# Retention of 512 tokens per head, computed in two chunks of 256 instead of one of 512

**Trace summary.** How to read it: one execution, slowest core, us unless ns; L and a number is a source line. 1 busy time by engine, 2 the same in 40 slices (tenths; PEclk the granted TensorE clock), 3 DMA queues, 4 the chain that set the end, 5 groups by cost and what they waited for, 6 DMA issues and landing times.

```text
span 3199.7 us, 51673 instructions; the slowest of 8 cores (3162.1 to 3199.7 us)
## 1 busy us (share of the span) xinstructions
PE 3010.7 (94%) x16008; PEld 1416.0 (44%) x16008; DVE 1639.6 (51%) x3246; ACT 1021.2 (32%) x1817; POOL 927.6 (29%) x1075
## 2 busy tenths in 40 slices
PE   4899999979999999999999999999999999999987
PEld 2344444434444444444444444444444444444443
DVE  3555562166626635465364635556354644557255
ACT  3322231154422334232441325222251325322141
POOL 1111125336145315222341314313242214213132
PEclk9779999999999999999999999999999999999999
DMA  9467666738675454434444464444444344444433
GB/s 212 87 146 148 172 132 156 169 88 206 150 218 189 135 175 146 152 124 173 139 158 148 130 213 156 158 134 171 144 153 152 125 166 148 155 132 152 145 119 119
DMA packets 140568, 487.47 MB, mean 152 GB/s; under 512 B 17808, under 2 KB 18320, under 8 KB 139280
## 3 DMA queue, kind: packets, MB, share of 16 engines
q1 hardware_dynamic: 116032, 401.64, 37.7%
q0 software_dynamic: 22544, 82.06, 13.9%
q10 hardware_dynamic: 1728, 0.46, 0.1%
HBM read 466.87 MB, written 79.09 MB: 171 GB/s over the span
## 4 chain that ended last, share of the span: by engine, by line
PE 78%; DVE 7%; DMA 5%; issue 3%; ACT 3%; POOL 2%; SPq 0%; DVEq 0%; POOLq 0%; ACTq 0%
PE ps L1066 17%; PE ps L1090 8%; PE ps L954 7%; PE ps L963 7%; PE ps L938 7%; PE ps L1043 6%; PE ps L1029 6%; PE ps L1021 5%; PE ps L1036 3%; PE ps L1055 3%; DMA wbf<-ring 2%; DVE tmp L1456 2%; PE ps L990 2%; DMA ring<-wpan 2%; PE ps L1003 1%
## 5 line engine op out<-in xcount | busy, mean ns | idle before, releaser
L1066 PE MATMUL ps<-hT,ring 128*128 128x512 bf16 (+1 forms) x2816 | 613.6, 380 | 8.9 <-ACT hT L1151 6.4
L1066 PEld LDWEIGHTS ps<-hT,ring 128*128 128x128 bf16 x2816 | 275.2, 98 | 335.0 <-issue 16.7
L1021 PE MATMUL ps<-hT,ring 128*128 128x512 bf16 x1536 | 347.5, 385 | 26.2 <-ACT onb L1203 20.1
L1502 DVE SCALAR_TENSOR_TENSOR tmp<-ps,fwt,tmp 128x511 f32<-128x511 f32 x352 | 263.0, 748 | 202.1 <-POOL tmp L1683 144.6
L1467 DVE TENSOR_TENSOR tmp<-tmp,ps 128x512 f32<-128x512 f32 x128 | 88.2, 689 | 417.3 <-PE ps L1036 211.2
L1090 PE MATMUL ps<-ring,gbuf 128*128 128x512 bf16 x1144 | 250.7, 379 | 2.2 <-DVE side L1290 1.1
L938 PE MATMUL ps<-hT,ring 128*128 128x512 bf16 x1024 | 237.9, 393 | 11.3 <-DVE mv L1271 7.5
L1021 PEld LDWEIGHTS ps<-hT,ring 128*128 128x128 bf16 x1536 | 150.0, 99 | 210.3 <-issue 42.7
L1029 PE MATMUL ps<-hT,ring 128*128 128x512 bf16 x1024 | 233.1, 381 | 3.8 <-DMA ring<-wbf 3.8
L954 PE MATMUL ps<-ring,hT 128*128 128x512 bf16 x1024 | 232.2, 386 | 3.0 <-DVE tr L1382 2.2
L963 PE MATMUL ps<-hT,ring 128*128 128x512 bf16 x1024 | 231.7, 385 | 0.0
(11 more groups left out here) (207 smaller groups left out, 4247.8 us busy)
## 6 DMA issues: line engine op xcount, KB each, us to landing
ring<-wbf SPq DMA_DIRECT2D x576, 512.0 KB, 3.7
ring<-wpan POOLq DMA_DIRECT2D x94, 512.0 KB, 7.9
wbf<-ring SPq DMA_DIRECT2D x94, 512.0 KB, 8.7
yp<-xa POOLq DMA_DIRECT2D x30, 512.0 KB, 3.6
xa<-xp SPq DMA_DIRECT2D x28, 512.0 KB, 10.0
ring<-wmod POOLq DMA_DIRECT2D x24, 512.0 KB, 10.2
rs_o<-S_p SPq DMA_DIRECT2D x16, 512.0 KB, 6.2
seqrow<-grow SPq DMA_DIRECT2D x6, 1024.0 KB, 7.5
```

The lines of the kernel that those rows point to most:

```text
L1021: i = t.matmul(ps[:, 0:T], lhsT=wk[:, kc * 256 + off:kc * 256 + off + 128], rhs=h[:, kc, 0:T], start=kc == 0, stop=kc == 7)
L1066: i = t.matmul(ps[:, t0:T], lhsT=wf[:, kc * 256 + off:kc * 256 + off + 128], rhs=h[:, kc, t0:T], start=kc == 0, stop=kc == 7)
L1502: v.scalar_tensor_tensor(out=y[:, o + 2 - k:o + L], in0=fa[:, o:o + L - 2 + k], scalar=fwt[:, f, k:k + 1], in1=y[:, o + 2 - k:o + L], op0= ...
```

**Timings so far.**

| | before |
|---|---|
| time, median of 2 runs | 3198.41 us (3192.37 to 3204.46) |
| profiled execution: time; span of the slowest core | 3201.26 us; 3199.7 us |
| spans of the 8 cores | 3162.1 to 3199.7 us |
| granted TensorE clock, by core | 0.975 to 0.983 |
| TensorE (PE) busy | 3010.7 us, 94% |
| VectorE (DVE) busy | 1639.6 us, 51% |
| ScalarE (ACT) busy | 1021.2 us, 32% |
| GpSimd (POOL) busy | 927.6 us, 29% |
| PE's part in the chain that ended last | 78% |

**Task.**

```python
def _retention_block(q, k, v, state, log_g):
    L = q.shape[1]
    idx = jnp.arange(L, dtype=jnp.float32)
    diff = idx[:, None] - idx[None, :]
    decay = jnp.where(diff >= 0.0, jnp.exp(log_g[:, None, None] * jnp.maximum(diff, 0.0)), 0.0)
    scores = jnp.einsum("bqhd,bkhd->bhqk", q, k) * decay[None]
    inner = jnp.einsum("bhqk,bkhe->bqhe", scores, v)
    q_dec = jnp.exp(log_g[None, :] * (idx[:, None] + 1.0))
    cross = jnp.einsum("bqhd,bhde->bqhe", q, state) * q_dec[None, :, :, None]
    k_dec = jnp.exp(log_g[None, :] * (L - 1.0 - idx[:, None]))
    new_state = (jnp.exp(log_g * L)[None, :, None, None] * state
                 + jnp.einsum("bkhd,bkhe->bhde", k * k_dec[None, :, :, None], v))
    return inner + cross, new_state
```

**Modification.** The 512 tokens are taken as two chunks of 256. Scores are computed within a chunk alone (key block 0 against queries 0 to 255, block 1 against its own 128, the same in the second chunk), two score blocks to a bank. R2 becomes two parts, (a, 0) and (a, 1). Part 0 first sums the keys and values of chunk 0 into two banks that are held, then computes the outputs of the first two blocks. From the two banks the middle state is made in `Sbf[:, 1]`: by VectorE as S + kv/gL, or by ScalarE as kv/gL where the state is zero. Part 1 computes the last two blocks from their scores and the middle state, then adds chunk 1's keys and values to the same two banks and lets them go. Statistics, roots and normalisation run per chunk. `Sbf` holds the incoming state in slot 0 for every head (before: slot a % 2). The decay of a score's key is now one per-partition scalar, and the mask is the same for all heads.

```diff
     def score(self, rb):
-        return rb if self.smp else [0, 4, 7, 9][rb]
+        return rb if self.smp else [0, 2, 3, 5][rb]
+    def keys_seen(self, rb):
+        return (self.n, 0) if self.smp else ((256, 0), (128, 256))[rb % 2]
+    def part(self, a):
+        return (a, 0, range(len(self.rb))) if self.smp else (a[0], a[1], range(2 * a[1], 2 * a[1] + 2))
...
-    order = [("R2", P, 0), ("ON", P, 0), ("V", P, 2), ("R1", P, 1), ("END", before, 0), ("OT", P, 0), ("Q", P, 2), ("QR", P, 2), ("SG", P, 2)]
+    order = [("R2", P, (0, 0)), ("ON", P, (0, 0)), ("R2", P, (0, 1)), ("ON", P, (0, 1)), ("V", P, 2), ("R1", P, 1), ("END", before, 0), ("OT", P, 0), ("Q", P, 2), ("QR", P, 2), ("SG", P, 2)]
...
+        def mid_ready(P, a):
+            return (act_done, act.at("mid", P.idx, a)) if P.zero else (dve_done, dve.at("mid", P.idx, a))
...
+            def keys_and_values(P, a, si, c, rbs):
+                t.wait_ge(dve_done, dve.at("ktok", P.idx, a, rbs[-1]))
+                if c:
+                    t.wait_ge(*mid_ready(P, a))
+                for e in range(2):
+                    ps = bank("kv", P.idx, a, si, e) if c else open_bank("kv", P.idx, a, si, e, hold=not P.smp)
+                    for rb in rbs:
+                        i = t.matmul(ps[:, :], lhsT=ktv(P, rb)[:, e * 128:(e + 1) * 128], rhs=vv(P, a, rb),
+                                     start=rb == rbs[0] and c == 0, stop=rb == rbs[-1], skip_group_check=c == 1)
+                    i.then_inc(pe_done, pe.step(("kv0" if c == 0 and not P.smp else "kv", P.idx, a, si, e)))
...
                 elif kind == "R2":
-                    t.wait_ge(act_done, act.at("v", p, a, len(P.rb) - 1))
-                    if not P.zero:
+                    a, c, rbs = P.part(a)
+                    t.wait_ge(act_done, act.at("v", p, a, rbs[-1]))
+                    if not P.smp and c == 0:
+                        keys_and_values(P, a, 0, 0, rbs)
+                    if not P.zero and c == 0:
                         t.wait_ge(act_done, act.at("Sbf", p, a, len(P.segs) - 1))
-                    for rb, (si, ib, t0, slot) in enumerate(P.rb):
+                    for rb in rbs:
+                        si, ib, t0, slot = P.rb[rb]
                         ps = open_bank("o", p, a, rb)
                         t.wait_ge(dve_done, dve.at("smT", p, a, rb))
-                        for jb in range(ib + 1):
+                        first_jb = 2 * c
+                        for jb in range(first_jb, ib + 1):
                             i = t.matmul(ps[:n, :], lhsT=smv(P, P.score(rb - ib + jb) + ib - jb), rhs=vv(P, a, rb - ib + jb),
-                                         start=jb == 0, stop=P.zero and jb == ib)
-                        if not P.zero:
+                                         start=jb == first_jb, stop=P.zero and c == 0 and jb == ib)
+                        if c:
+                            t.wait_ge(*mid_ready(P, a))
+                        if c or not P.zero:
                             for e in range(2):
-                                i = t.matmul(ps[:n, :], lhsT=qkv(P, a, 0, e)[:, t0:t0 + n], rhs=Sbf[:, si if P.smp else a % 2, e, :],
+                                i = t.matmul(ps[:n, :], lhsT=qkv(P, a, 0, e)[:, t0:t0 + n], rhs=Sbf[:, si if P.smp else c, e, :],
                                              start=False, stop=e == 1)
...
+                    elif c:
+                        keys_and_values(P, a, 0, 1, rbs)
                         for e in range(2):
+                            banks.let_go(("kv", p, a, 0, e))
...
+                elif kind == "R2" and P.zero and a[1] == 0:
+                    a, c, rbs = P.part(a)
...
+                    for e in range(2):
+                        s.wait_ge(pe_done, pe.at("kv0", p, a, 0, e))
+                        s.activation(out=Sbf[:, 1, e, :], in_=bank("kv", p, a, 0, e)[:, :], func=AF.Copy, scale=float(1.0 / P.gL[a])) \
+                            .then_inc(act_done, act.step(("mid", p, a)))
...
-                        v.scalar_tensor_tensor(out=smv(P, sc0), in0=ps[:n, 0:n], scalar=float(GAMMA[a] ** (-128.0 * ib)),
-                                               in1=maskt[:n, a, 0:n], op0=ALU.mult, op1=ALU.mult) \
-                            .then_inc(dve_done, dve.step(("free", "sc", p, a, rb), ("smT", p, a, rb)))
-                        later = P.segs[si][1] // n - 1 - ib
-                        if later:
-                            v.tensor_scalar(out=smT[:, sc0 + 1:sc0 + 1 + later, :],
...
+                        out = smv(P, sc0) if P.smp else smT[:].rearrange("p b t -> p (b t)")[:, sc0 * 128:sc0 * 128 + w]
+                        v.scalar_tensor_tensor(out=out, in0=ps[:n, c0:c0 + w], scalar=offt[:n, a, ib:ib + 1], in1=maskt[:n, 0:w],
+                                               op0=ALU.mult, op1=ALU.mult) \
...
+                    if c == 0 and not P.zero and not P.smp:
+                        v.wait_ge(act_done, act.at("Sbf", p, a, 0))
...
+                        for e in range(2):
+                            v.wait_ge(pe_done, pe.at("kv0", p, a, 0, e))
+                            v.scalar_tensor_tensor(out=Sbf[:, 1, e, :], in0=bank("kv", p, a, 0, e)[:, :], scalar=float(1.0 / P.gL[a]),
+                                                   in1=Sv(P, a, 0)[:, e, :], op0=ALU.mult, op1=ALU.add).then_inc(dve_done, dve.step(("mid", p, a)))
```

More of the change, by code:

```diff
@@ L435, in xnb_turns @@
             heads = (P.idx, a)
-        elif kind == "ON" and not P.smp:
-            rows_done[(P.idx, a)] = order[-1]
+        elif kind == "ON" and not P.smp and a[1] == 0:
+            rows_done[(P.idx, a[0])] = order[-1]
     return turn, order, heads_done, rows_done
@@ L968, in tensor_program @@
                     for rb, (si, ib, t0, slot) in enumerate(P.rb):
-                        end = P.segs[si][0] + P.segs[si][1]
-                        ps = open_bank("sc", p, a, rb)
+                        w, c0 = P.keys_seen(rb)
+                        if c0 == 0:
+                            ps = open_bank("sc", p, a, rb)
                         for e in range(2):
-                            i = t.matmul(ps[:n, 0:end - t0], lhsT=qkv(P, a, 1, e)[:, t0:t0 + n], rhs=qkv(P, a, 0, e)[:, t0:end],
+                            i = t.matmul(ps[:n, c0:c0 + w], lhsT=qkv(P, a, 1, e)[:, t0:t0 + n], rhs=qkv(P, a, 0, e)[:, t0:t0 + w],
                                          start=e == 0, stop=e == 1)
@@ L996, in tensor_program @@
                         i.then_inc(pe_done, pe.step(("o", p, a, rb)))
-                    t.wait_ge(dve_done, dve.at("ktok", p, a, len(P.rb) - 1))
-                    for si in range(len(P.segs)):
-                        rbs = [rb for rb, x in enumerate(P.rb) if x[0] == si]
-                        for e in range(2):
[L1001 to L1005, removed]
+                    if P.smp:
+                        for si in range(len(P.segs)):
+                            keys_and_values(P, a, si, 0, [si])
+                    elif c:
+                        keys_and_values(P, a, 0, 1, rbs)
+                        for e in range(2):
+                            banks.let_go(("kv", p, a, 0, e))
@@ L1181, in scalar_program @@
                                 s.wait_ge(pe_done, pe.at("o", p, a - 1, si))
+                            if si:
+                                s.wait_ge(pe_done, pe.at("o", 0, a, 3))
                         else:
@@ L1186, in scalar_program @@
                                 s.wait_ge(dve_done, dve.at("S", p - 1, a, 0, 1))
[L1187 to L1188 removed]
+                            if a:
+                                s.wait_ge(pe_done, pe.at("o", p, a - 1, 1))
                             elif p == 2:
@@ L1191, in scalar_program @@
                             else:
-                                s.wait_ge(pe_done, pe.at("o", p - 1, a + 2, 3))
-                        s.copy(out=Sbf[:, si if P.smp else a % 2, :, :], in_=Sv(P, a, si)).then_inc(act_done, act.step(("Sbf", p, a, si)))
+                                s.wait_ge(pe_done, pe.at("o", p - 1, 3, 1))
+                        s.copy(out=Sbf[:, si if P.smp else 0, :, :], in_=Sv(P, a, si)).then_inc(act_done, act.step(("Sbf", p, a, si)))
+                elif kind == "R2" and P.zero and a[1] == 0:
+                    a, c, rbs = P.part(a)
+                    if p == 1:
+                        s.wait_ge(pe_done, pe.at("o", 8, a, 1))
+                    elif a:
+                        s.wait_ge(pe_done, pe.at("o", 1, a - 1, 3))
+                    for e in range(2):
+                        s.wait_ge(pe_done, pe.at("kv0", p, a, 0, e))
+                        s.activation(out=Sbf[:, 1, e, :], in_=bank("kv", p, a, 0, e)[:, :], func=AF.Copy, scale=float(1.0 / P.gL[a])) \
+                            .then_inc(act_done, act.step(("mid", p, a)))
                 elif kind == "ON":
-                    s.wait_ge(pool_done, pool.at("rsH", p, a))
+                    a, c, rbs = P.part(a)
```

(49 more changed lines are left out.)

27 lines of the change are left out of this document (15 added, 12 removed).

**Outcome.** Change in run time: -0.85%.

The changed kernel takes 0.9915 of the time of before, with a 95% interval of 0.9893 to 0.9938: 27 us less, between 20 and 34. In some executions the four cores of a die are granted a lower clock over the whole span (0.83 in one of 3615.6 us), and the ratios here leave these out, while the medians of all runs, 3181.5 us against 3201.79, do not.

A forecast was written before the change was run, and what follows sets the result against it. TensorE was taken to set the pace in the retention stages, with a new wait for VectorE's middle state. Six later passes at 2 us gave 12 us, the first period say 2: 3186 us, range 3160 to 3214.

The forecast's parts named there:

- The first period gains its 3.5 us at most, less what ScalarE's middle state makes it wait: First period: smaller score products gain at most 3.5 us; less TensorE's wait for ScalarE's middle state, say 2 us.
- About 35 us less TensorE work: Retention stages: fewer score and value product columns, 24 x 1.30 + 8 x 0.44, about 35 us less TensorE work.
- The fourth head waits about 6 us for the middle state, in place of the 3.3 us bank wait: Later pass, fourth head: VectorE's conv backlog holds TensorE about 6 us, replacing the 3.3 us output-bank wait; head 0.5 us slower.
- The first three heads: Later pass: TensorE waits for VectorE's middle state some 0.4, 0 and 1 us in the first, second and third head.
- The lighter score eviction: Later pass, fourth head: less score eviction shrinks VectorE's conv backlog by about 1 us.
- A later pass gains 2 us: Each later pass: heads give 0.9 + 1.3 + 0.3 - 0.5 = 2 us; six passes 12 us.
- The forecast's strongest way to the slower side: Fourth head: bank wait stays and the new wait adds, about +7 us each pass instead of +0.5, giving 3225 us.

**Why the prediction was right in its range and short in its size.**

The prediction gave 3186 us, some 16 us less than the time of before here, within 2% of it; measured were 27 us less.

**The main cause of the measured outcome** is that TensorE waits less for PSUM banks in the first period, where two prompt passes and the samples are interleaved. The stretch from the start to the end of its retention and conv tasks fell from 464.4 to 447.0 us (medians of the six cores of each execution whose clock was not lowered there). That is 17 us, where the six later passes gave some 3 together. Of the 17.4 us, 3.9 lie ahead of the first retention outputs, 2.2 of them in the very first head, whose scores and keys open three banks instead of five. The other 13.5 are 6.7 us less idle time of TensorE, 3.1 us of smaller score products and up to 2.6 us that the clock took less, which leaves about 1 unexplained.

The statistics and normalisation in halves, per two blocks instead of once per head, are the largest single part. Put alone on the kernel before, with all its matmuls, they took the stretch to 452.4 us, 12.0 less; undone in the changed kernel, they let it rise by 8.0 to 455.0. One place shows how: a wait of 1.81 us for a bank that ScalarE had yet to read became 0.66 us, and 32 matmuls behind it went from 8.75 to 7.07 us because the granted clock no longer fell to half.

**"The first period gains its 3.5 us at most, less what ScalarE's middle state makes it wait": the step that failed.** The smaller score products are worth 8 x 0.44 us there. But the step counted work alone, and took the first period to have no waits that the change could shorten; that the first two output rows are normalised earlier was counted for the fourth head of a later pass and nowhere else. The trace of before had such waits: on core 3, 7.2 us in four waits of the transposes for `onb`, and 8.9 us in four waits of the outputs. After, the first are 0.7 us, with 0.4 more for a key-value bank, and the second 8.4. It also had 5 us of waits in the very first head, while the scores and keys open their five banks; with three banks this task takes 5.0 instead of 7.3 us. What ScalarE's middle state was to cost did not show: in the second head it was made from 205.6 to 206.65, and TensorE wanted it at 207.17.

**"About 35 us less TensorE work": right as a count, and not as time.** Where the products were left out and nothing made in their place, the kernel took 0.991 (0.9873 to 0.9947) of before, some 29 us less where 42 us of matmuls were gone. A later pass showed 4.3 of its 5.2 us.

**"The fourth head waits about 6 us for the middle state, in place of the 3.3 us bank wait": right in kind, too long by 1 to 3 us.** Measured were 2.9 to 4.6 us, mostly 4.0 to 4.6, and the old wait for the normalised output was gone. The first three heads waited 0, 0 and 0.5 us, where 0.4, 0 and 1 were given. The lighter score eviction, put at about 1 us, was worth 0.7 (1.97 to 1.31 us of VectorE).

**"A later pass gains 2 us": mis-sized, 0.7 to 1.0 measured in four of the six.** Two terms were missing. A wait of 2.9 us for the bank of the conv gate, 1.0 to 1.2 us before, came earlier in the same head; together a pass waits 7.9 us instead of 5.2. And the half clock behind the longer wait cost 2.1 us in ten matmuls and 0.6 in the 72 behind them (1796.06 to 1812.23, for 15.5 at full speed), where the old one cost 1.9 (56 matmuls in 13.95 us for 12.1). Against 4.7 us less work from R2 to D, these two leave about 1.1 us (4.7 - 2.7 - 0.9), and that stretch showed 0.1; the rest is in gaps too small for the list of waits, and was not traced further. What a pass did gain lies in the score products of its first head, ahead of this stretch.

**The two errors lie on opposite sides.** Six later passes gave some 3 us instead of 12, the first period 17 instead of some 2. That the sum stayed near is luck, and the range of 54 us was wide enough for it.

**The forecast's strongest way to the slower side**, both waits in the fourth head and 3225 us, did not come, since the halves did remove the old one.

What stays open: with the halves undone, the changed kernel still gains 9.4 us in the first stretch. Smaller score products explain 3.5 and the three banks in the first head 2.2. Between the first R2 and D its idle time was no less than before (25.1 us against 23.5), but the clock took 5.1 us instead of 11.1, and the trace shows one long wait split into two short ones. Which part of the change splits the waits is not shown: bringing the key-value banks forward alone made the stretch longer (469 against 464 us), and leaving the products out alone shortened it by 6.7 with the idle time and the clock much as before.

With the middle state made earlier, ahead of the head's second part, a later pass got 2.3 us shorter and TensorE waited for conv results instead. To get more, VectorE's conv tasks would have to be out of the way, which was not tried.

**What to carry to other kernels.**

When an arithmetic change also splits a step, price the split by itself: here statistics per two blocks, which came along with the chunks, gave banks back earlier and alone took 12.0 us off the first stretch, where leaving the matmuls out alone took 6.7. Read the waits of every stage that the changed code runs in, not of one repeated stage; the interleaved first period had four waits of some 2 us that the steady passes did not have. A new dependence on a busy helper engine costs what stands ahead of it in that engine's queue: two 0.64-us instructions cost 4.5 us, because two conv tasks came first.

**What the runs showed of the hardware.**

- A wait of some 2 us can be paid twice. Behind 1.81 us (with 2.17 us shortly before), 32 matmuls took 8.75 us, the granted clock at 0.57 in their first part; behind 0.66 us they took 7.07 at 1.00. Behind 4.55 us the next ten took 4.22 us at 0.50, where 2.16 is the full-speed time. It is not always so: in the kernel with the products left out, 56 matmuls behind a wait of 3.93 us took 12.09 us at 1.00:

```profile
1793.96 12.25 PE L1022 MATMUL ps<-hT,ring 128*128 128x512 bf16 x56 [3.93 <-ACT onb L1204]
1806.05 1.06 PE L1014 MATMUL ps<-idb,onb 128*128 128x128 bf16 x16
```

- A third level of the clock shows in the first period, on some cores only. Before, core 1 was granted 0.81 from 160 to 225 us and its 32 Q matmuls took 8.57 us; core 3 was granted 0.95 over the same stretch. Cores 0 and 1, both at 0.81, reached their first D some 15 us late (476 and 482 us against 459 to 469 on the others), and the time is that of the slowest core. The rows, over that stretch, of core 1 and then of core 3:

```profile
160.00:225.00 65.00, 65.00 (x367) 29.59 (x365) 30.94 (x82) 15.48 (x28) 5.57 (x11) 0.81 0.64 142
```

```profile
160.00:225.00 65.00, 59.11 (x391) 28.25 (x389) 33.52 (x92) 21.59 (x36) 8.27 (x15) 0.95 0.64 140
```

  The Trainium skill (TensorE: Matmul & The Clock Gate, Part 1) says that three busy cores of a die bring the whole die to 13/16, or 0.8125, for as long as the load lasts. The level agrees. The rest does not in the profiled executions of before and after: with eight cores busy, two cores of a die were at 0.81 and the other two were not, on core 1 the level ended at 240 us, and the mean over the whole span was 0.970 to 0.983. For these executions the measurement decides.
- The same pair of VectorE instructions of the conv task took 1.61 us at 1788.09 and 4.83 us at 1779.52. In the slow one's time GpSimd ran two 128x1024 operations of 2.35 and 2.61 us (1778.71 and 1781.20); in the fast one's it ran nothing after 1787.3. On every core of both traces, 104 of the 128 instructions of this line of the 128x512 form took 0.75 us each, none of them while GpSimd ran an operation of 128x1024, and the 24 that took 1.8 to 2.65 us all overlapped one.
